# Position bias as a factor exp(bias) multiplied by VectorE, value products three tiles behind their scores, six buffers of P

## The edit

For the tiles of the selected and window branches that need a bias or a mask, the bias matmuls are gone. The tables hold exp(bias) (0 where masked) in float32; ScalarE writes the exponential of the bare scores to one of two float32 buffers (E32, the memory of `rq`), and VectorE multiplies it by the table into PT (`bm`). There are 308 such tiles. The compressed tiles keep their bias matmuls. The value products of every tile come three tiles behind the scores instead of two, and PT has six buffers instead of four.

```diff
-    c["c_tw4"] = np.where(p > j, 0.0, -8.0 * BIG).astype(np.float32)
+    c["c_tw4"] = (p > j).astype(np.float32)
...
+def near(tile):
+
+    return {0: "TD", 1: "TS", 4: "TW" if tile.kind == "w" else None}.get(tile.c - tile.keys) if tile.kind != "c" else None
...
-        if len(lag) == 2:
+        if len(lag) == 3:
             weigh(lag.pop(0))
         G[-1][1].append(("ex", t))
+        if near(TILES[t]) is not None:
+            G[-1][1].append(("bm", t))
         lag.append(t)
...
+NEAR = [t for t, tile in enumerate(TILES) if near(tile) is not None]
...
-    PT = [sb("PT%d" % i, [128, 512], BF16) for i in range(4)]
+    PT = [sb("PT%d" % i, [128, 512], BF16) for i in range(6)]
...
-    TD = [sb("TD%d" % i, [128, 2, 4, 128], BF16) for i in range(2)]
-    TS1 = [sb("TS1%d" % i, [128, 2, 4, 128], BF16) for i in range(2)]
+    TD = sb("TD", [128, 2, 4, 128], F32)
+    TS1 = sb("TS1", [128, 2, 4, 128], F32)
...
-    TW4 = sb("TW4", [128, 128], BF16)
+    TW4 = sb("TW4", [128, 128], F32)
...
+    E32 = rq
...
         if tile.kind == "c":
-            near = 128 - 8 * tile.c + 128 * tile.keys
-            return [(EW[:, near:near + 128], TCn[i][:, g, :, :]) for i in range(2)] if near >= 0 else []
-        return [(ident[:, :], t) for t in key_tables(tile)]
-
-    def key_tables(tile):
-        g = tile.g
-        if tile.keys == tile.c:
-            return [TD[0][:, g, :, :], TD[1][:, g, :, :]]
-        if tile.keys == tile.c - 1:
-            return [TS1[0][:, g, :, :], TS1[1][:, g, :, :]]
-        if tile.kind == "w" and tile.keys == tile.c - 4:
-            return [TW4[:, :].unsqueeze(1).to_broadcast([128, 4, 128])]
+            at = 128 - 8 * tile.c + 128 * tile.keys
+            return [(EW[:, at:at + 128], TCn[i][:, g, :, :]) for i in range(2)] if at >= 0 else []
         return []
...
-            q.wait_ge(*S["ex"].at(t))
+            q.wait_ge(*S["ex" if near(tile) is None else "bm"].at(t))
             for h in range(4):
-                mm = pe.matmul(bank[:, wid * h:wid * h + wid], lhsT=PT[t % 4][:, 128 * h:128 * h + 128],
+                mm = pe.matmul(bank[:, wid * h:wid * h + wid], lhsT=PT[t % 6][:, 128 * h:128 * h + 128],
...
+        def tabs():
+            q.wait_ge(*S["tabld"].all())
+            for g in range(2):
+                for ti, table in enumerate((TD, TS1)):
+                    act.activation(out=table[:, g, :, :], in_=stage[3 * g + ti][:, :].rearrange("p (h q) -> p h q", h=4),
+                                   func=AF.Exp).then_inc(*S["tabx"].up(g, ti))
...
         def ex(t):
             q.wait_ge(*S["sc"].at(t))
-            act.activation(out=PT[t % 4][:, :], in_=psb[bank_of["sc", t]][:, :], func=AF.Exp, scale=0.125).then_inc(*S["ex"].up(t))
+            out = PT[t % 6]
+            if near(TILES[t]) is not None:
+
+                i = NEAR.index(t)
+                if i >= 2:
+                    q.wait_ge(*S["bm"].at(NEAR[i - 2]))
+                out = E32[i % 2]
+            act.activation(out=out[:, :], in_=psb[bank_of["sc", t]][:, :], func=AF.Exp, scale=0.125).then_inc(*S["ex"].up(t))
...
+        def bm(t):
+            tile = TILES[t]
+            which = near(tile)
+            table = (TD if which == "TD" else TS1)[:, tile.g, :, :] if which != "TW" else TW4[:, :].unsqueeze(1).to_broadcast([128, 4, 128])
+            q.wait_ge(*S["ex"].at(t))
+            q.wait_ge(*S["tabx"].all())
+            v.tensor_tensor(out=PT[t % 6][:, :].rearrange("p (h q) -> p h q", h=4), in0=E32[NEAR.index(t) % 2][:, :].rearrange("p (h q) -> p h q", h=4),
+                            in1=table, op=ALU.mult).then_inc(*S["bm"].up(t))
```

More of the change, by code:

```diff
@@ L166 @@
 COMPUTE = (
-    "memset tabmm tabcp tabs0 tabs wst hbmm hbias "
+    "memset tabmm tabcp tabs0 tabs tabx wst hbmm hbias "
     "sq ssum ln rt h xf gate up th t act dmm dn "
@@ L170 @@
     "cw hadd hg htr hcp ctail kc kc32 kcs kbd kln kex kct vm vc "
-    "sc ex pvc pvw pvs lmax lrec imp max1 mrep max2 ns coef yb0 nst qm wrec wcoef wtmp yb1 srec scoef stmp yb2 ytr yc "
+    "sc ex bm pvc pvw pvs lmax lrec imp max1 mrep max2 ns coef yb0 nst qm wrec wcoef wtmp yb1 srec scoef stmp yb2 ytr yc "
     "om oa"
@@ L1086, in yc @@
                      in_=psb[bank_of["ytr", c]][:, :].rearrange("p (a q) -> p a q", a=4)).then_inc(*S["yc"].up(c))
-        walk(dict(tab=tab, tabl=tabl, sq=sq, ln=ln, rt=rt, th=tanh, cs=cs, u=u, qsq=qsq, qk=qk, vg=vg, vw=vw, vrs=vrs, hg=hg, hcp=hcp,
+        walk(dict(tab=tab, tabl=tabl, tabs=tabs, sq=sq, ln=ln, rt=rt, th=tanh, cs=cs, u=u, qsq=qsq, qk=qk, vg=vg, vw=vw, vrs=vrs, hg=hg, hcp=hcp,
                   kcs=kcs, kln=kln, ex=ex, qm=qm, yc=yc))
@@ L1121, in tabs @@
             for g in range(2):
[L1122 to L1127, removed]
+                src = stage[3 * g + 2][0:16, :].rearrange("p (h q) -> p h q", h=4)
+                v.tensor_scalar(out=TCn[0][0:16, g, :, :], in0=src, scalar1=8.0, scalar2=None, op0=ALU.mult).then_inc(*S["tabs0"].up(g))
+                q.wait_ge(*S["tabs0"].at(g))
+                v.scalar_tensor_tensor(out=TCn[1][0:16, g, :, :], in0=src, scalar=8.0, in1=TCn[0][0:16, g, :, :],
+                                       op0=ALU.mult, op1=ALU.subtract).then_inc(*S["tabs"].up(g))
         def hn(ni, k):
@@ L1328, in vector_program @@
         setup()
-        walk(dict(tabs=tabs, hn=hn, t=t_step, act=act_step, dr=dr_step, qk=qk, vw=vw, vn=vn, gadd=gadd, hadd=hadd, kc32=kc32_step, kct=kct,
+        walk(dict(tabs=tabs, bm=bm, hn=hn, t=t_step, act=act_step, dr=dr_step, qk=qk, vw=vw, vn=vn, gadd=gadd, hadd=hadd, kc32=kc32_step, kct=kct,
                   vc=vc, p1=p1, p2=p2, p3=p3, wc=wc, sw=sw, oa=oa))
@@ L1338, in small_constants @@
             p.dma_start(out=ident[:], in_=dr["c_ident"]).then_inc(*S["cpl"].dma("ident"))
-            p.dma_start(out=TW4[:], in_=dr["c_tw4"]).then_inc(*S["cpl"].dma("TW4"))
             p.dma_start(out=EW[:], in_=dr["c_ew"]).then_inc(*S["cpl"].dma("EW"))
@@ L1416, in setup @@
             const("tril", tril, dr["c_tril"])
+            const("tw4", TW4[:], dr["c_tw4"])
             for hh in range(2):
```

## The program it belongs to

```python
s_c = einsum(qb, kc) * SCALE + rb[:, :, t5_bucket(dist_c)]
p_c = softmax(where(valid_c, s_c, NEG)) * valid_c;   o_c = p_c @ vc
imp = einsum(p_c, overlap); imp = where(eligible, where(forced, FORCE, imp), -1.0)
_, idx = lax.top_k(imp, 16)                       # blocks of 64 keys
s_s = einsum(qb, ks_blocks[idx]) * SCALE + rb[..., t5_bucket(dist_s)]
o_s = softmax(where(dist_s >= 0, s_s, NEG)) @ vs_blocks[idx]
s_w = einsum(qb, kwb) * SCALE + rb[:, :, t5_bucket(dist_w)]
o_w = softmax(where((dist_w >= 0) & (dist_w < 512), s_w, NEG)) @ vwb
o = gb[..., 0:1] * o_c + gb[..., 1:2] * o_s + gb[..., 2:3] * o_w
```

## Baseline

| | |
|---|---|
| time before, median of 3 | 3410.28 us (3409.43 to 3558.34) |
| the profiled execution, its own time | 3404.67 us |
| its span, slowest core | 3403.1 us (cores 3383.0 to 3403.1) |
| granted TensorE clock by core | 0.979 to 0.983 |
| TensorE matmul busy | 3137.2 us (92%) |
| ScalarE busy | 1598.9 us (47%) |
| VectorE busy | 1288.3 us (38%) |
| chain of work that ended last | PE 77%, DMA 9%, ACT 5%, issue 4%, DVE 3% |

### Profiler output for the unedited kernel

How to read it: one execution, slowest core, us unless ns; L and a number is a source line. 1 busy time by engine, 2 the same in 40 slices (tenths; PEclk the granted TensorE clock), 3 DMA queues, 4 the chain that set the end, 5 groups by cost and what they waited for, 6 DMA issues and landing times.

```text
span 3403.1 us, 60977 instructions; the slowest of 8 cores (3383.0 to 3403.1 us)
## 1 busy us (share of the span) xinstructions
PE 3137.2 (92%) x20188; PEld 1506.2 (44%) x20188; DVE 1288.3 (38%) x2845; ACT 1598.9 (47%) x2819; POOL 162.0 (5%) x308
## 2 busy tenths in 40 slices
PE   5677997799999999999999999999999999999998
PEld 2223443344444444445444454444544445445543
DVE  3233542154434434344434424244242442433232
ACT  2123342244524554266524664257742577577731
POOL 2121001100000100000000100001000000000000
PEclk9988999899999999999999999999999999999999
DMA  9998378954464444534364434633245322422244
GB/s 190 212 201 189 113 183 165 210 147 146 119 170 132 134 130 134 155 92 125 117 170 125 117 89 136 172 89 122 81 134 171 86 91 73 139 72 67 68 133 133
DMA packets 247766, 453.54 MB, mean 133 GB/s; under 512 B 32395, under 2 KB 55179, under 8 KB 246188
## 3 DMA queue, kind: packets, MB, share of 16 engines
q1 hardware_dynamic: 208620, 372.14, 38.0%
q0 software_dynamic: 35136, 74.30, 11.8%
q10 hardware_dynamic: 3712, 3.21, 0.4%
HBM read 434.10 MB, written 62.44 MB: 146 GB/s over the span
## 4 chain that ended last, share of the span: by engine, by line
PE 77%; DMA 9%; ACT 5%; issue 4%; DVE 3%; SPq 2%; ACTq 0%; DVEq 0%; POOL 0%; POOLq 0%
PE psb L725 16%; PE psb L702 16%; PE psb L712 15%; PE psb L859 10%; PE psb L885 5%; PE psb L861 4%; PE psb L911 3%; PE psb L739 3%; PE psb L799 2%; ACT PT L1075 2%; DMA W<-scr_w 1%; DMA W<-w 1%; DMA W<-wg 1%; DMA W<-wd 1%; PE psb L691 1%
## 5 line engine op out<-in xcount | busy, mean ns | idle before, releaser
L1075 ACT ACTIVATE PT<-psb 128x512 bf16<-128x512 f32 x1452 | 847.1, 597 | 386.1 <-PE psb L859 192.7
L712 PE MATMUL psb<-hF,W 128*128 128x512 bf16 x2816 | 767.5, 383 | 21.8 <-DMA W<-wu 17.7
L702 PE MATMUL psb<-hF,W 128*128 128x512 bf16 x2816 | 766.4, 384 | 19.2 <-DVE hF L1138 12.1
L725 PE MATMUL psb<-actT,W 128*128 128x512 bf16 x2816 | 720.0, 382 | 17.9 <-DMA W<-wd 17.8
L985 ACT ACTIVATE th<-psb 128x512 f32<-128x512 f32 x352 | 210.2, 597 | 621.0 <-PE psb L702 616.7
L1144 DVE SCALAR_TENSOR_TENSOR th<-th,psb 128x512 f32<-128x512 f32 x352 | 241.3, 686 | 613.2 <-ACT th L985 612.7
L859 PE MATMUL psb<-QS,KS 128*128 128x512 bf16 x1056 | 401.2, 380 | 40.2 <-ACT PT L1075 38.9
L702 PEld LDWEIGHTS psb<-hF,W 128*128 128x128 bf16 x2816 | 257.2, 99 | 285.6 <-issue 51.0
L885 PEld LDWEIGHTS psb<-Vs,PT 128*128 128x128 bf16 x4224 | 268.0, 98 | 245.8 <-issue 10.4
L712 PEld LDWEIGHTS psb<-hF,W 128*128 128x128 bf16 x2816 | 252.0, 98 | 271.6 <-issue 48.7
L725 PEld LDWEIGHTS psb<-actT,W 128*128 128x128 bf16 x2816 | 252.1, 98 | 267.4 <-issue 40.8
(11 more groups left out here) (158 smaller groups left out, 2476.9 us busy)
## 6 DMA issues: line engine op xcount, KB each, us to landing
W<-scr_wg SPq DMA_DIRECT2D x308, 256.0 KB, 2.9
W<-scr_wu SPq DMA_DIRECT2D x308, 256.0 KB, 2.9
W<-scr_wd SPq DMA_DIRECT2D x224, 256.0 KB, 2.7
W<-scr_w SPq DMA_DIRECT2D x224, 128.0 KB, 3.9
W<-scr_wd SPq DMA_DIRECT2D x112, 192.0 KB, 2.4
W<-scr_wfm SPq DMA_DIRECT2D x84, 256.0 KB, 3.5
outT<-xb POOLq DMA_DIRECT2D x64, 256.0 KB, 3.1
W<-scr_wo SPq DMA_DIRECT2D x56, 256.0 KB, 2.8
```

The costliest lines, as they stand in the source:

```text
L702: mm = pe.matmul(psb[bank_of["gate", n, f]][:, :], lhsT=wt[:, k, :], rhs=hF[:, k, :], start=k == 0, stop=k == 7)
L712: mm = pe.matmul(psb[bank_of["up", n, f]][:, :], lhsT=wt[:, k, :], rhs=hF[:, k, :], start=k == 0, stop=k == 7)
L725: mm = pe.matmul(psb[bank_of["dn", n, d]][:, :], lhsT=wt[:, f - 8 * s, :], rhs=actT[:, f, :], start=f == 0, stop=f == NF - 1)
L1075: act.activation(out=PT[t % 4][:, :], in_=psb[bank_of["sc", t]][:, :], func=AF.Exp, scale=0.125).then_inc(*S["ex"].up(t))
```

## Measured

The edit hardly moved the run time (-0.26%).

The changed kernel takes 0.9974 of the time before (95% interval 0.9961 to 0.9986), some 9 us of 3400: about a quarter of a per cent faster, where 3325 us had been forecast. Its profiled execution took 3397.43 us, its slowest core 3395.9 us.

The account below looks back on a forecast made before the run. TensorE was taken to bound the kernel where the change acts, a late attention stage (busy 188 of 200 us). Sum: 3410 - 121 (bias matmuls removed) + 35 (late-stage losses) = about 3325 us, range 3285 to 3372.

Parts of the forecast that it names:

- what TensorE is spared: TensorE's stream, spread evenly over eight attention stages: 560 bias matmuls of 0.216 us removed, 121 us saved.
- what VectorE gives back: Late attention stages, rows of four near tiles: 0.5 to 1.6 us lost in 32 to 40 units, some 35 us.
- ScalarE's limit: Late stages: a score already waited 0.49 us for an exponential; near tiles will no longer let ScalarE catch up.
- The way to the other side: Every stage: in-order VectorE holds back products, float buffers, FFN bank releases, 0.45 us at 308 tiles; 3430 us; slower 0.06.
- The product's price: VectorE: 308 products of 128x512 at 0.69 us each, 213 us more.

## Looking back

### Why the prediction was wrong

**The main cause of the outcome.** The change took matmuls worth over 100 us from TensorE and lost nearly all of it again, because VectorE, which works in order, brought the products of the near tiles (those that need a bias or a mask) late. The exponentials of four near tiles come one after another; the products that they need were put between the importance sums, the top-k steps, a gated sum and the FFN's products. With the product left out, and nothing else altered, the kernel took 0.9685 of the time before instead of 0.9974, and its eight attention stages (one for each block of 512 tokens) were 96.0 us shorter in sum (1616.9 against 1712.9). With the whole computation and only the waiting steps of VectorE moved behind the near tiles, it took 0.9845, and the last four stages lost 58.9 of the 77.7 us that they had over the kernel without the product (1008.6, 949.6 and 930.9 us). VectorE's busy time in the seventh stage was the same, 104 and 106 us. So most of the late loss comes from order, not from load. In these stages TensorE then waited 12.9 us for a gated sum that the new order had put off (0.2 us in the changed kernel), which may be most of the 18.7 us that remained; the rest was not taken apart.

**Right: what TensorE is spared.** The forecast was 560 matmuls of 0.216 us, 121 us, all on TensorE's stream. With value products three tiles behind and six buffers, but the bias still in matmuls, the stages took 1725.2 us; with the bias matmuls gone and no product, 1616.9. That is 108.3 us. The three tiles of distance themselves took 7.7 us, for which the sum had no term. Net of both, about 101 us were to be had. That step was nearly right, and it shows that the late stages were bound by TensorE in the main, not by ScalarE.

**Right in kind, wrong in size: what VectorE gives back.** The prediction named the mechanism, products of four near tiles that share VectorE with the importance sums, the top-k steps and the FFN's products, and priced it at 35 us: 0.5 to 1.6 us in each late unit of 128 queries, and nothing in the early stages, where it was held to be hidden. It measured 96.0 us in all: 77.7 in the 32 units of the last four stages, 2.4 us a unit, and 18.3 in the first four. This term is the step that failed; with 96 in place of 35 the same sum gives 3385 us, and 3405 us with 101 in place of 121 too.

**Why that term was too small.** Its two ingredients were nearly right. The prediction gave the row 6 to 7 us on VectorE and had TensorE need the last of the four products after some 5 us. In the 28 late units in which four near tiles follow one another, the fourth product was done 6.4 us after the first tile's exponential (mean over the trace of the changed kernel); without the product TensorE began the fourth tile's value product 4.5 us after that exponential. With the product it began 7.0 us after it, 2.5 us later. The prediction's own figures leave 1 to 2 us a unit, and it took 0.5 to 1.6, in the mean 1.1 or less (35 us over 32 units). So what was mis-sized is how much of the row stays hidden: with three tiles of distance TensorE had 4.5 us, and what the row took beyond that came through in full. Whether a larger distance would hide more was not tried.

**ScalarE's limit and the two buffers.** The prediction expected near tiles to rob ScalarE of time to catch up. Without the product, every late stage was 8 to 14 us shorter than before the change, and the waits of score matmuls for an exponential were 55.9 us against 53.0 before, so this cost little. The trace after the change shows 95.7 us in which ScalarE waits for a product, which looks like a shortage of float buffers. With four buffers that wait was 1.7 us, the value products waited 64.8 us instead of 46.5, and the time was 0.9984 of before.

**The range.** Its upper end, 3372 us, leaves room for a loss of 83 us beside the full 121 us of gain. The terms as written, 0.5 to 1.6 us in 32 to 40 units, give 16 to 64 us. The loss was 96 us and the gain 101, so the outcome lay above the range. The way to the other side, 3430 us, was priced at every one of 308 near tiles; the measured loss sits behind the rows of four.

**The product's price.** The Trainium skill, "VectorE: DVE Perf Modes", section on the TRN2 errata, gives (N + 151) / 0.96 ns for a float32 tensor_tensor add, 691 ns at 512 columns. The trace agrees for this product, which writes bfloat16: 678 to 694 ns, and 0.60 us from start to start where two follow without a wait. The price of one product was not the error.

### What to carry to other kernels

An engine that is 40% busy over a stage can still be the one that is waited for: list what it does, in its own order, between the moment its new input is ready and the moment the result is needed, and price the whole of that list. When work is moved to an in-order engine, its less urgent steps have to be moved behind it: here one condition in the plan was worth 59 us in four stages, and it cost 24 us in the one stage that had no room to put the steps off. When a wait stands in the profile at a small ring of buffers, ask what its consumer waits for before the ring is widened.

### What the runs showed of the hardware

Removing 121 us of matmuls by their stream rate lowered TensorE's busy time by only 72 us (3137.2 to 3064.9), while the span fell by 7: a matmul's record is 0.38 us long where the stream needs 0.216 us, so matmuls that start up to 0.38 us apart show no idle time. The Trainium skill, "Trainium Kernel Development and Optimization", section on performance expectations, calls matmul busy time a bad metric for how close a kernel is to its roofline, because matmuls are pipelined; this trace agrees. A product of a float32 tile with a bfloat16 table took VectorE 0.682 to 0.685 us in the mean, with a float32 table 0.683 to 0.685.
